# Order of small matmuls in the RWKV-7 and mLSTM chains of a hybrid decoder step

## The edit

The matmuls of five PSUM fills are put into another order: all that is accumulated into one head's region comes in succession, instead of one term for all heads and then the next term. With it, `start=True` is set at the first matmul of every region instead of the first of a bank. In the two `by_sequence` groups and the mLSTM sample group, all eight sequences of a head come in succession. In `ml_make_pe` the mask matmul and its wait for a bank move behind the gate matmuls.

```diff
@@ rw_chain_pe
-                    mm(b[p, hs], NT[p, s, h], Vr[p, s, hs], start=(h == 0), stop=False, skip_group_check=True)
-                for h, j, k, q, hs in heads():
-                    if k == 0:
+                    mm(b[p, hs], NT[p, s, h], Vr[p, s, hs], start=True, stop=False, skip_group_check=True)
+                    if h % 2 == 0:
                         pe.wait_ge(chain_z, pe.due(chain_z))
-                    ins = mm(b[p, hs], Ap[:, s, h, p], Z[:, c, j], start=False, stop=True, skip_group_check=True)
+                    ins = mm(b[p, hs], Ap[:, s, h, p], Z[:, c, h // 2], start=False, stop=True, skip_group_check=True)
...
-                for pair in PAIRS:
-                    for x, right in ((1, Vr[:, s]), (0, SA)):
-                        for h, j, k, q, hs in heads()[pair]:
-                            ins = mm(b[q, j * 64:(j + 1) * 64], BKr[p, s, x, hs], right[p, hs], start=(x == 1), stop=(x == 0), skip_group_check=True)
+                for h in range(4):
+                    j, q, hs = h // 2, slice(64 * (h % 2), 64 * (h % 2) + 64), slice(h * 64, (h + 1) * 64)
+                    mm(b[q, j * 64:(j + 1) * 64], BKr[p, s, 1, hs], Vr[p, s, hs], start=True, stop=False, skip_group_check=True)
+                    ins = mm(b[q, j * 64:(j + 1) * 64], BKr[p, s, 0, hs], SA[p, hs], start=False, stop=True, skip_group_check=True)
...
-                for h, j, k, q, hs in heads():
-                    mm(b[q, j * 64:(j + 1) * 64], Z[:, c, j], Rp[:, s, h, p], start=(j == 0), stop=False, skip_group_check=True)
-                for left, right in ((SA, E1), (Vr[:, s], E2)):
-                    for h, j, k, q, hs in heads():
-                        ins = mm(b[q, j * 64:(j + 1) * 64], left[p, hs], right[p, s, h], start=False, stop=(right is E2), skip_group_check=True)
+                for j in range(2):
+                    for k in range(2):
+                        h, q = 2 * j + k, slice(64 * k, 64 * k + 64)
+                        hs, o = slice(h * 64, (h + 1) * 64), b[q, j * 64:(j + 1) * 64]
+                        mm(o, Z[:, c, j], Rp[:, s, h, p], start=True, stop=False, skip_group_check=True)
+                        mm(o, SA[p, hs], E1[p, s, h], start=False, stop=False, skip_group_check=True)
+                        ins = mm(o, Vr[p, s, hs], E2[p, s, h], start=False, stop=True, skip_group_check=True)
@@ rw_sample_pe (the SA, E1 and Vr, E2 matmuls are regrouped in the same way)
-                for j in range(2):
+                for h, j, k, hs in heads:
                     for q in range(NB):
                         t = slice(q * TS, (q + 1) * TS)
-                        for k in range(2):
-                            ins = mm(b[halves[k], P + j * 64 + q * TS:P + j * 64 + (q + 1) * TS], ZS[:, j, q], x[:, s, 2 * j + k, t], start=True, stop=True, skip_group_check=True)
+                        ins = mm(b[halves[k], P + j * 64 + q * TS:P + j * 64 + (q + 1) * TS], ZS[:, j, q], x[:, s, h, t], start=True, stop=True, skip_group_check=True)
@@ ml_make_pe
-            pe.wait_ge(ra.read, ra.freed())
-            decays = ra.next()
-            mask = mNeg if i < 8 else mNegS
-            mm(decays[0:m, 0:256].rearrange("p (h c) -> p h c", h=4), ident[0:m, 0:m], mask[0:m].unsqueeze(1).broadcast_to([m, 4, 64]), start=True, stop=False, skip_group_check=True)
             pe.wait_ge(rv.read, rv.freed())
             b = rv.next()
...
             ins.then_inc(rv.full, 1)
+            pe.wait_ge(ra.read, ra.freed())
+            b = ra.next()
+            mask = mNeg if i < 8 else mNegS
+            mm(b[0:m, 0:256].rearrange("p (h c) -> p h c", h=4), ident[0:m, 0:m], mask[0:m].unsqueeze(1).broadcast_to([m, 4, 64]), start=True, stop=False, skip_group_check=True)
@@ ml_chain_pe
-                for o in (0, P):
-                    for h, j, k, q, hs in heads():
-                        z = mZ[:, c, j, 64:65].broadcast_to([P, 64]) if o else mZ[:, c, j, 0:64]
-                        mm(b[q, o + j * 64:o + (j + 1) * 64], z, mQS[:, h, p], start=(o == j == 0), stop=False, skip_group_check=True)
-                for o in (0, P):
-                    for h, j, k, q, hs in heads():
-                        ins = mm(b[q, o + j * 64:o + (j + 1) * 64], ones[p, 0:64] if o else mV[p, s, h, 0:64], mAT[p, h], start=False, stop=True, skip_group_check=True)
+                for h, j, k, q, hs in heads():
+                    num, den = b[q, j * 64:(j + 1) * 64], b[q, P + j * 64:P + (j + 1) * 64]
+                    mm(num, mV[p, s, h, 0:64], mAT[p, h], start=True, stop=False, skip_group_check=True)
+                    mm(num, mZ[:, c, j, 0:64], mQS[:, h, p], start=False, stop=True, skip_group_check=True)
+                    mm(den, ones[p, 0:64], mAT[p, h], start=True, stop=False, skip_group_check=True)
+                    ins = mm(den, mZ[:, c, j, 64:65].broadcast_to([P, 64]), mQS[:, h, p], start=False, stop=True, skip_group_check=True)
@@ ml_sample_pe (for each head: one matmul of mV or ones, then the eight sequences, for num and then for den)
+            for h, j, k, q, hs in heads():
+                for o, lhs, c, w in ((0, mV[0:64, s, h, 0:64], 0, 64), (P, ones[0:64, 0:64], 64, 65)):
+                    mm(b[q, o + j * 64:o + (j + 1) * 64], lhs, mAT[0:64, h], start=True, stop=False, skip_group_check=True)
+                    for g in range(NB):
...
```

More of the change, by code:

```diff
@@ L1686, in rw_sample_pe @@
             b = rv.next()
[L1687 to L1690, removed]
+            for h, j, k, hs in heads:
+                o = b[halves[k], j * 64:(j + 1) * 64]
+                mm(o, SA[0:64, hs], E1[0:64, s, h], start=True, stop=False, skip_group_check=True)
+                mm(o, Vr[0:64, s, hs], E2[0:64, s, h], start=False, stop=True, skip_group_check=True)
             by_sequence(b, Rp)
@@ L2214, in ml_make_pe @@
             ins.then_inc(rv.full, 1)
+            pe.wait_ge(ra.read, ra.freed())
+            b = ra.next()
+            mask = mNeg if i < 8 else mNegS
+            mm(b[0:m, 0:256].rearrange("p (h c) -> p h c", h=4), ident[0:m, 0:m], mask[0:m].unsqueeze(1).broadcast_to([m, 4, 64]), start=True, stop=False, skip_group_check=True)
             for h in range(4):
                 for c in range(nb):
-                    ins = mm(decays[64 * c:64 * c + 64, h * 64:(h + 1) * 64], sel4[:, h, 0:64], g_lf[:, o + 64 * c:o + 64 * c + 64], start=False, stop=True, skip_group_check=True)
+                    ins = mm(b[64 * c:64 * c + 64, h * 64:(h + 1) * 64], sel4[:, h, 0:64], g_lf[:, o + 64 * c:o + 64 * c + 64], start=False, stop=True, skip_group_check=True)
             ins.then_inc(ra.full, 1)
@@ L2391, in ml_sample_pe @@
             b = rv.next()
[L2392 to L2400, removed]
+            for h, j, k, q, hs in heads():
+                for o, lhs, c, w in ((0, mV[0:64, s, h, 0:64], 0, 64), (P, ones[0:64, 0:64], 64, 65)):
+                    mm(b[q, o + j * 64:o + (j + 1) * 64], lhs, mAT[0:64, h], start=True, stop=False, skip_group_check=True)
+                    for g in range(NB):
+                        z = mZS[:, j, g, c:w]
+                        t = slice(g * TS, (g + 1) * TS)
+                        ins = mm(b[q, o + j * 64 + g * TS:o + j * 64 + (g + 1) * TS], z if c == 0 else z.broadcast_to([P, 64]),
+                                 mQS[:, h, t], start=False, stop=True, skip_group_check=True)
             ins.then_inc(rv.full, 1)
```

## What the kernel has to compute

```python
x += 0.5 * SwiGLU_a(rms(x))
p = rms(x) @ W_in
x += W_out @ [RWKV7(p_rw) | mLSTM(p_ml) | NSA(p_nsa)]   # 4 + 4 + 8 heads of 64
x += MemXAttn(rms(x), mem)
x += 0.5 * SwiGLU_b(rms(x))
```

```python
# RWKV-7
X2 = NT^T Vr + Ap^T Z            # Z: state of the head
SA = -(TT^T X2)
Z  = decay * (Z + BK1^T Vr + BK0^T SA)
Y  = Z_old^T Rp + SA^T E1 + Vr^T E2
# mLSTM
num = mZ^T mQS + mV^T mAT
den = n^T mQS + ones^T mAT
```

## The kernel as it stood

| | before |
|---|---|
| median of 3 runs | 3630.09 us |
| the profiled execution's own time | 3644.32 us |
| span of the profiled execution | 3642.5 us |
| TensorE matmul busy | 3347.7 us (92%) |
| TensorE weight load busy | 2487.9 us (68%) |
| VectorE busy | 1553.9 us (43%) |
| ScalarE busy | 640.6 us (18%) |
| mean granted TensorE clock | 0.949 |

### Its profile

How to read it: one execution, slowest core, us unless ns; L and a number is a source line. 1 busy time by engine, 2 the same in 40 slices (tenths; PEclk the granted TensorE clock), 3 DMA queues, 4 the chain that set the end, 5 groups by cost and what they waited for, 6 DMA issues and landing times.

```text
span 3642.5 us, 51474 instructions
## 1 busy us (share of the span) xinstructions
PE 3347.7 (92%) x20462; PEld 2487.9 (68%) x20462; DVE 1553.9 (43%) x3864; ACT 640.6 (18%) x1528; POOL 303.2 (8%) x396
## 2 busy tenths in 40 slices
PE   7999898999999999997777868988899999999998
PEld 5666565666567777665555644444588999999998
DVE  2445603223322323315644458743465555243333
ACT  1000011001011101012223326630111112111111
POOL 3111100000000000000011100000022330000000
PEclk9999999999999999997878879999999999999999
DMA  7565544332334333345445431031045775356775
GB/s 184 174 185 173 175 151 110 99 98 86 90 108 144 99 107 86 93 139 119 61 91 167 130 98 59 7 131 29 15 153 172 235 240 191 122 184 204 232 236 189
DMA packets 628072, 488.73 MB, mean 134 GB/s; under 512 B 92996, under 2 KB 587964, under 8 KB 623356
## 3 DMA queue, kind: packets, MB, share of 16 engines
q1 hardware_dynamic: 590156, 400.06, 37.2%
q0 software_dynamic: 13824, 67.12, 6.0%
q10 hardware_dynamic: 23856, 18.27, 1.6%
HBM read 419.85 MB, written 70.73 MB: 135 GB/s over the span
## 4 chain that ended last, share of the span: by engine, by line
PE 81%; DVE 10%; DMA 3%; issue 2%; ACT 1%; SPq 1%; DVEq 0%; POOL 0%; ACTq 0%; POOLq 0%
PE psum L4468 22%; PE psum L411 17%; PE psum L421 9%; PE psum L442 7%; PE psum L451 3%; PE psum L3787 3%; PE psum L1419 2%; DVE arena L3642 1%; PE psum L3551 1%; PE psum L3561 1%; PE psum L3540 1%; PE psum L3945 1%; PE psum L2725 1%; PE psum L4060 1%; DVE arena L3661 1%
## 5 line engine op out<-in xcount | busy, mean ns | idle before, releaser
L4468 PE MATMUL psum<-arena 128*128 128x192 f32 (+1 forms) x5544 | 882.2, 321 | 24.6 <-DVE arena L4606 10.5
L4468 PEld LDWEIGHTS psum<-arena 128*128 128x128 f32 x5544 | 863.8, 192 | 42.7 <-DVE arena L4606 19.3
L411 PE MATMUL psum<-arena 128*128 128x384 f32 (+1 forms) x2112 | 679.3, 477 | 19.0 <-DMA arena<-in_rw_a 8.6
L411 PEld LDWEIGHTS psum<-arena 128*128 128x128 f32 x2112 | 396.3, 192 | 245.4 <-issue 19.4
L421 PE MATMUL psum<-arena 128*128 128x384 f32 (+1 forms) x1056 | 334.5, 474 | 0.0
L421 PEld LDWEIGHTS psum<-arena 128*128 128x128 f32 x1056 | 198.1, 191 | 113.9 <-issue 2.2
L442 PE MATMUL psum<-arena 128*128 128x384 f32 (+3 forms) x816 | 267.9, 484 | 6.0 <-DVE arena L559 6.0
L442 PEld LDWEIGHTS psum<-arena 128*128 128x128 f32 (+1 forms) x816 | 151.4, 190 | 100.5 <-issue 21.7
L4606 DVE SCALAR_TENSOR_TENSOR arena<-psum,arena 128x192 f32<-128x192 f32 (+1 forms) x336 | 113.7, 345 | 167.1 <-PE psum L4468 165.8
L3787 PE MATMUL psum<-arena 128*128 128x384 f32 (+1 forms) x384 | 125.2, 484 | 7.4 <-issue 7.4
L451 PE MATMUL psum<-arena 128*128 128x264 f32 (+3 forms) x576 | 130.7, 387 | 0.0
(11 more groups left out here) (589 smaller groups left out, 3695.5 us busy)
## 6 DMA issues: line engine op xcount, KB each, us to landing
arena<-in_ffa_up SPq DMA_DIRECT2D x132, 512.0 KB, 5.3
arena<-in_ffb_up SPq DMA_DIRECT2D x88, 512.0 KB, 4.4
arena<-in_ffa_down SPq DMA_DIRECT2D x48, 704.0 KB, 4.7
arena<-ws SPq DMA_DIRECT2D x44, 768.0 KB, 6.5
arena<-in_w_in SPq DMA_DIRECT2D x27, 1024.0 KB, 5.8
arena<-in_ffb_down SPq DMA_DIRECT2D x48, 384.0 KB, 3.6
ws<-arena SPq DMA_DIRECT2D x22, 768.0 KB, 5.8
arena<-ws SPq DMA_DIRECT2D x24, 576.0 KB, 5.2
```

The source lines that it names most:

```text
L411: ins = mm(b[:, 0:n], w[:, g, k], hC[:, k, 0:n], start=(k == 0), stop=(k == KD - 1))
L4468: ins = pe.eng.matmul(out, left[:, k], right[:, k], start=(first and k == 0), stop=(k == n - 1), skip_group_check=True)
```

## On the chip

The edit cost 2.8% of the run time.

The kernel after the change takes 3732.01 us (median of 4 runs, 3724.86 to 3740.94) against 3630.8 us; the ratio is 1.0282, with a 95% interval of 1.0254 to 1.0309. It is slower by about 102 us, outside the predicted range and more than three times the predicted loss.

A forecast was written before the change was run, and what follows sets the result against it. TensorE was taken to set the pace most of the time. Of 30 us in prompt chunks, 23 count in full; half of the other 7 and the sample tile's 10 gives 9: +30 or so, 3660 us, range 3634 to 3680.

The forecast's parts named there:

- TensorE sets the pace: Prompt tiles 0 to 5, woven with dense work: added matmul time lengthens the kernel in full, 23 us of 30.
- half of it counts in the last stage and the sample tile: Last stage and sample tile: of the other 7 us and the 10 us, half counted, 9 us.
- The first bank (NT, Ap) stays on one half either way: NT/Ap bank: same output half before and after, z never waited for long there; no added time counted.
- The output bank: Prompt chunks' output bank: 24 - 3 = 21 records of 75 ns, 1.58 us for 0.38 + 0.61.
- the mLSTM bank: Prompt chunks' mLSTM bank: 32 - 3 = 29 records, 2.18 us for 0.61 + about 0.52.
- runs on one half: Reordered banks: neighbours on one half don't overlap, only one record per switch is hidden; 30 us in 16 chunks.
- the state bank: Prompt chunks' state bank: 16 - 3 = 13 records of 75 ns, 0.98 us for 0.61.
- the strongest way to the other side: TensorE starts free-half matmuls ahead of queued busy-half ones, pairs overlap as before, time stays at 3630; no separate chance.
- The terms of the prompt chunks: State, output and mLSTM banks: about 0.9 us and 1.0 us in each of 16 chunks, 30 us.
- The sample tile: Sample tile: 64 records go from 2.91 us to perhaps 5, twice, the mLSTM one gains as much again; 10 us.
- The mask matmul: Moving the mask matmul was claimed to be worth nothing.

The follow-up runs named there:

- E1: Not a run: a matmul of the output bank, 64 contraction rows, behind Z; 0.26 us after the change.
- E2: Not a run: a matmul of the output bank, 64 contraction rows, behind E1 and writing the same region; 0.12 us after the change.

## Looking back

### Why the prediction was wrong

The kernel became 102 us slower where 30 had been forecast. The prediction priced a matmul by the half of the output that it and its neighbours write, and put a change of contraction size at nothing. That is the step that failed, and the change of size is the main cause of the 102 us. Head by head, the new order changes between contraction over 64 rows (NT, E1, E2, mV, ones) and over 128 rows (Ap, Z, mZ, n) at almost every matmul. A matmul behind one of the other size costs 0.26 us, behind one of the same size and half 0.12 us: about 0.14 us for a change. In one prompt chunk the changes inside the banks rise from 1 to 7 in the NT/Ap bank, from 1 to 7 in the output bank and from 1 to 15 in the mLSTM bank, 26 more, or 416 in 16 chunks. The banks lost 0.84, 1.53 and 2.97 us a chunk; with 0.05 of the state bank that is 5.4 us, 86 us in 16 chunks at full clock. For each further change that is 0.14 us in the NT/Ap bank, where all heads of a chunk write one half of the output, and 0.26 and 0.21 us in the output and mLSTM banks. There the two halves worked side by side before (16 matmuls of the mLSTM bank in 1.13 us, 0.07 each), and with a change at almost every matmul that overlap is lost as well.

Two runs show it from both sides. With the contraction size made to alternate in the kernel before, while the halves alternated as they did and no region was written twice in a row, the kernel took 3712.6 us against 3642.9, 70 us of loss. With the new order kept but the 64-row terms of the NT/Ap and mLSTM banks contracted over all 128 rows (which computes something else), the ratio to before fell from 1.0282 to 1.0079, and the mLSTM bank from 4.10 to 1.47 us. The Trainium skill ("TensorEngine Tiling (Array Packing)", Key Properties under Tiling Modes) says that a change of the tiling mode, not of the tile alone, makes TensorE drain. The traces agree that a change has a price: 0.26 us for a matmul behind one of the other size, 0.12 without the change.

The price stood in the trace of before, but not in its merged rows. A matmul shows there as two records; the last record of NT (L1525) and the first of Ap (L1529) start 0.15 us apart, where starts inside either block are 0.06 us apart:

```profile
695.81 0.22 PE L1525 MATMUL psum<-arena 64*64 64x64 f32 x1
695.96 0.27 PE L1529 MATMUL psum<-arena 128*64 128x64 f32 x1
```

Point by point:

- That TensorE sets the pace and added matmul time counts in full in the passes woven with dense work: right. Between the two profiled executions these passes end 70 us later, and the banks of their twelve chunks grew by 65 us. That half of it counts in the last stage and the sample tile fits too: their banks grew by some 35 us, and the stage by 18. Two of the mLSTM banks there took 6.4 us each, at a granted clock of 0.50 (1.2 GHz), which the prediction did not have; in the 9 us before them TensorE was busy for 6.7.
- "The first bank (NT, Ap) stays on one half either way" and so adds nothing: this step failed most plainly. The half is the same, but 64 and 128 rows now alternate; 1.21 us became 2.05, 13 us in all.
- The output bank was put at 1.58 us and took 2.52, the mLSTM bank at 2.18 and took 4.10. The missing term is again the change of size.
- The term that was there, runs on one half, was priced about twice too high. The prediction hid one record at each switch of halves and charged 75 ns for every other. With runs of four and the sizes kept together, the state bank took 0.89 us where that gives 1.13, the mLSTM bank 1.64 for 2.18, and the kernel lost 15 us (9 to 20), not 34. One reason is the 75 ns: it was read from a block of 0.60 us, and 0.14 of them are the change of size at its head; the records of such a block are 58 ns apart. The other is that, by the recorded starts, matmuls of the free half go ahead of queued ones of the busy half: in the state bank of the changed kernel, with runs of two, 0.66 us was measured and 0.98 predicted. The prediction had named this as the strongest way to the other side, and for this one bank it nearly held.
- The terms of the prompt chunks add up to 32 us and not 30: 0.37, 0.59 and 1.05 in each of 16.
- The sample tile was given 10 us of matmul time, half of it counting. Its banks grew by about 9; with only its new order and the moved mask matmul in the kernel, the time was 3647.6 us against 3642.9, by the ratio's interval from 4 us less to 7 us more. The mask matmul was said to be worth nothing; it shares that interval, and was not run by itself.

Of the 102 us the alternating sizes alone gave 70. The banks of the changed kernel lose 0.9 us a chunk more than in that run, 14 us, and the sample tile at most 7. The rest, some 10 to 20 us with an uncertainty of about 12, was not traced to a line.

### What to carry to other kernels

When small matmuls are accumulated, keep those of one contraction size together, across heads and across PSUM banks, and let neighbours within a block write different halves of the output; here the first is worth about 0.14 us a change and 0.21 to 0.26 where halves could overlap. An order that looks tidier, one region at a time, cost 2.8% here, where the sizes differ. Count the changes of shape in the order of issue before pricing the matmuls by the block rates of the old trace.

### What the hardware showed that was not expected

- A matmul of 64 by 64 with 64 contraction rows and one with 128 rows cost the same in a block of one size and one half: 0.12 us, two records.
- Writing the same region twice in a row costs nothing extra in a block of one size: E2 behind E1 takes 0.12 us.
- The change need not be one of contraction size. Between the last record of Ap (128 rows, 64 output partitions) and the first of the dense matmul behind it (128 rows, 128 output partitions) 0.15 us pass as well (694.17 and 694.32 in the changed kernel).
- In the kernel with 128 rows throughout, the record of head 1's first matmul (L2349 at 852.97) starts before the second record of head 0's third one (L2351 at 853.02) and before head 0's fourth (L2352 at 853.08), though both stand ahead of it in TensorE's program. The Trainium skill ("TensorE: Matmul & The Clock Gate", The mechanism, in the part on packing small matmuls) says that matmuls start strictly in program order; the starts recorded here differ from that, and the measurement decides. Whether the start of a record is when its columns enter the array was not tested.
